# Two-layer diffusion backbone with expert retrieval on one Trainium2 core: the second part of expert selection and the building of the gate table made one stage

## The chip, the cores and the metric

The kernel runs on one core of one Trainium2 chip. The metric is device time in microseconds (us) of one execution. A core has five engines with instruction queues of their own: TensorE (PE in the rows; its weight loads are PEld), VectorE (DVE), ScalarE (ACT), GpSimd (POOL) and SyncE (SP). They wait for each other through semaphores. Sixteen DMA engines move data between HBM and the on-chip memory; here the queues of SP and POOL issue their work.

## The reference, cut to what matters

The program is two layers over 256 context and 512 latent tokens of width 1024. The change lies wholly in the routing of the PEER block that ends each layer:

```python
def peer_route(h, w_q, sub_keys):
    t = h.shape[0]
    q = (h @ w_q).reshape(t, P_HEADS, 2, P_KEY_DIM // 2).astype(F32)
    s = jnp.einsum('thpd,hpnd->thpn', q, sub_keys.astype(F32))
    sv, si = lax.top_k(s, P_TOPK)                       # first part: 16 best of 128 keys, twice per head
    cand = sv[:, :, 0, :, None] + sv[:, :, 1, None, :]  # second part, from here on
    best, ci = lax.top_k(cand.reshape(t, P_HEADS, P_TOPK * P_TOPK), P_TOPK)
    i1 = jnp.take_along_axis(si[:, :, 0], ci // P_TOPK, axis=-1)
    i2 = jnp.take_along_axis(si[:, :, 1], ci % P_TOPK, axis=-1)
    experts = (i1 * P_N_KEYS + i2).reshape(t, P_HEADS * P_TOPK)
    gates = jax.nn.softmax(best, axis=-1).reshape(t, P_HEADS * P_TOPK)
    return experts, gates
```

with 8 heads, 128 keys and 16 picks per head, so 128 picks (i1, i2, gate) for each token. The block then needs, for each token, `sum over picks of gate * gelu(h . u_tab[expert]) * v_tab[expert]` over 128 x 128 experts.

## The kernel before, in words

Activations are kept as [128 features, token]. Weights arrive as 128 x 1024 tiles in a ring of four buffers `raw` and are split into a high part by ScalarE (L1441) and a low part by VectorE (L2027), each in four slots.

**Two ways to the experts.** In each layer some tokens are gathered: GpSimd fetches the 128 rows of each such token by indirect DMA (L1397). The others are dense: all 256 expert tiles pass TensorE for them, and a table of gates says what each expert counts. Layer 0 has 320 gathered and 448 dense tokens (tokens 320 to 767), layer 1 has 192 and 320 (tokens 448 to 767). The token tile that holds the first dense token is half gathered, half dense.

**Selection, second part** (`route`, L1003, L1846, L2442): for each tile of 128 tokens (six in layer 0, four in layer 1) VectorE forms candidates, takes the best 16 per head and turns their places into two slot numbers (`front`, `positions`; some 50 operations). ScalarE spreads these over 2048 columns (`lookup`, L1864) and takes the exponentials (L1868). VectorE compares and multiplies the spread twice (L2533, L2537), TensorE sums and turns it (`key_sums`), and ScalarE copies the result to `idxT` (L1873): for each token, in a column, the first keys, the second keys and, in dense tiles, the gates of its 128 picks. For gathered tiles `turn_picks` turns the keys back into row numbers for the indirect DMAs. Between the tiles TensorE works through modulation tiles (`mod_tile`, L694): 16 matmuls each of two columns on a weight tile fresh from HBM, 24 such tiles in layer 0 and 8 in layer 1, in portions given by `MOD_AFTER`. The gathered tiles come first, then the dense ones.

**Building the gates** (`build_gates`, L1084, L1885, L2602 and L1355 to L1385), a stage of its own after selection: for each dense token two 128 x 128 matrices are made, row k of them for pick k. The first has a one in the column of the first key; the second has the gate in the column of the second key. Their product on TensorE is the token's 128 x 128 table of gates. Tokens go in groups of four. In a group VectorE writes two or three of the first matrices with one comparison (L2613) and four or three of the second with one operation each (L2616). GpSimd writes the rest of the first (L1371, after copying their keys, L1366 and L1369). ScalarE writes every eighth of the second by two steps, the distance to the key and a ramp (L1891, L1896), and copies each group's four products from PSUM to `g_buf` (L1913). After eight groups (32 tokens, a block of 2 MB) SP stores `g_buf` to HBM. There are 112 groups in layer 0 and 80 in layer 1.

**The experts** start with the tiles that were loaded and split before the gates. `g_buf` lies apart from the split buffers. ScalarE, SP and TensorE go from the last group straight to the experts. GpSimd loads the gate table back (L1388) and, once the last store has landed, issues the gathers.

## Time and profile before

| | |
|---|---|
| time, median of 3 runs | 4220.79 us (4220.4 to 4223.05) |
| span of the profiled execution, first to last instruction | 4219.0 us |
| mean granted TensorE clock in it | 0.955 of full |
| PE busy | 3869.5 us (92%) |
| DVE busy | 3528.4 us (84%) |
| ACT busy | 1945.1 us (46%) |
| POOL busy | 1105.8 us (26%) |
| DMA | 1018 MB, mean 241 GB/s |

The profiled execution has no time of its own beside its span; the span is 1.8 us below the median. In time order, layer 0 has selection's second part from 803 us, its gates from 915 us and its experts from 1072 us; in layer 1 the three begin at 3041, 3118 and 3230 us. Most of the rest of the span is the two expert stages. Two cautions: a matmul's length in the rows is a modelled end, so that the spacing of starts tells the rate; and shares of the whole span average over stages that different engines bound, so a change in one stage has to be read from that stage's rows.

### The profile page before, as it was taken

What the parts mean: (1) busy time and instruction counts of PE and PEld (TensorE: products, weight loads), DVE (VectorE), ACT (ScalarE), POOL (GpSimd) and SP (SyncE); (2) the same over time, 40 slices, a digit from 0 to 9 for tenths busy, and PEclk for the clock granted to TensorE, in tenths of its full rate; (3) what the DMA queues carried; (4) which work ended last, traced back from release to release, by engine and by line L of the source; (5) the groups of instructions that cost most, each with busy time, mean ns of one, the idle gap of its engine ahead of it and who ended that gap; (6) DMA issues with size and microseconds to landing.
All of it is one profiled execution on the core that took longest, in us unless ns stands there. A gap on an engine that the chain in (4) does not pass through costs nothing. (4 is left out here: it accounts for less than half of the span.)

```text
span 4219.0 us, 69815 instructions
## 1 busy us (share of the span) xinstructions
PE 3869.5 (92%) x23631; PEld 3337.2 (79%) x23631; DVE 3528.4 (84%) x6910; ACT 1945.1 (46%) x3599; POOL 1105.8 (26%) x1095
## 2 busy tenths in 40 slices
PE   7969989988999999999999897898868999999998
PEld 6854468877888888888888776336767999999998
DVE  5387948999799999999999966666998899999998
ACT  4367532147444444444444355654246444444443
POOL 0000000039443434434334300000046333333332
PEclk9979999869999999999999998999979999999999
DMA  5102321246899999999999821112237999999997
GB/s 194 55 17 65 89 67 46 70 123 191 326 382 364 381 364 381 370 372 370 384 366 383 333 66 46 44 45 77 68 100 247 371 369 376 369 376 369 377 368 290
DMA packets 246997, 1018.18 MB, mean 241 GB/s; under 512 B 17121, under 2 KB 115521, under 8 KB 146641
## 3 DMA queue, kind: packets, MB, share of 16 engines
q0 software_dynamic: 85296, 599.59, 36.7%
q1 hardware_dynamic: 161504, 416.31, 28.2%
q8 instruction: 82, 1.34, 0.1%
q14 instruction: 115, 0.93, 0.1%
HBM read 963.34 MB, written 52.43 MB: 241 GB/s over the span
## 5 line engine op out<-in xcount | busy, mean ns | idle before, releaser
L1397 POOL DMA_INDIRECT rows<-rows,pick_i x512 | 790.6, 1544 | 1156.5 <-DVE y_tok L2663 653.2
L525 PE MATMUL psA<-h_hi,split_hi 128*128 128x448 f32 (+3 forms) x2768 | 971.8, 351 | 88.8 <-DVE xT L2642 54.7
L2027 DVE TENSOR_TENSOR split_lo<-raw,split_hi 128x1024 fp32r<-128x1024 f32 x596 | 727.9, 1221 | 303.2 <-ACT split_hi L1441 296.8
L525 PE MATMUL psA<-h_lo,split_hi 128*128 128x448 f32 (+3 forms) x2768 | 952.1, 344 | 0.0
L525 PE MATMUL psA<-h_hi,split_lo 128*128 128x448 f32 (+3 forms) x2768 | 951.8, 344 | 0.0
L1441 ACT ACTIVATE split_hi<-raw 128x1024 fp32r<-128x1024 f32 x596 | 628.3, 1054 | 304.2 <-DMA raw<-expert_pairs 153.4
L525 PEld LDWEIGHTS psA<-h_hi,split_hi 128*128 128x128 f32 x2768 | 527.5, 191 | 165.6 <-issue 112.8
L2651 DVE CUSTOM_DVE_ANT_1 rows<-rows,h_wide 128x1024 f32<-128x1024 f32 x512 | 624.8, 1220 | 25.5 <-DMA rows<-rows,pick_i 23.4
L2663 DVE SCALAR_TENSOR_TENSOR y_tok<-rows,pick_w,y_tok 128x1024 f32<-128x1024 f32 x444 | 569.1, 1282 | 5.9
L525 PEld LDWEIGHTS psA<-h_hi,split_lo 128*128 128x128 f32 x2768 | 527.3, 190 | 35.6
L525 PEld LDWEIGHTS psA<-h_lo,split_hi 128*128 128x128 f32 x2768 | 527.9, 191 | 33.3
L1959 ACT ACTIVATE pick_w<-pick_w 128x1 f32<-128x1 f32 x512 | 103.8, 203 | 833.2 <-DVE pick_w L2651 830.9
L525 PE MATMUL psV<-W_hi,split_hi 128*128 128x448 f32 (+2 forms) x1280 | 420.7, 329 | 5.0 <-DVE W_lo L2637 5.0
L525 PE MATMUL psV<-W_lo,split_hi 128*128 128x448 f32 (+2 forms) x1280 | 417.0, 326 | 0.0
L525 PE MATMUL psV<-W_hi,split_lo 128*128 128x448 f32 (+2 forms) x1280 | 416.9, 326 | 0.0
L525 PE MATMUL psA<-W_lo,split_hi 128*128 128x448 f32 (+1 forms) x896 | 308.1, 344 | 0.0
L525 PE MATMUL psA<-W_hi,split_hi 128*128 128x448 f32 (+1 forms) x896 | 307.8, 344 | 0.0
L525 PE MATMUL psA<-W_hi,split_lo 128*128 128x448 f32 (+1 forms) x896 | 307.6, 343 | 0.0
L525 PE MATMUL psA<-onehot 128*128 128x128 f32 x1536 | 223.0, 290 | 50.0 <-POOL onehot L1371 33.1
L525 PEld LDWEIGHTS psV<-W_hi,split_hi 128*128 128x128 f32 x1280 | 241.3, 189 | 24.7 <-DVE W_lo L2637 11.8
L525 PEld LDWEIGHTS psA<-onehot 128*128 128x128 f32 x1536 | 188.8, 194 | 84.4 <-issue 82.1
L525 PEld LDWEIGHTS psV<-W_hi,split_lo 128*128 128x128 f32 x1280 | 241.7, 189 | 9.1
(344 smaller groups left out, 6321.3 us busy)
## 6 DMA issues: line engine op xcount, KB each, us to landing
raw<-expert_pairs SPq DMA_DIRECT2D x256, 1024.0 KB, 7.2
gates<-g_buf SPq DMA_DIRECT2D x22, 2048.0 KB, 8.7
raw<-tiles SPq DMA_DIRECT2D x84, 512.0 KB, 3.7
raw<-mod_tiles SPq DMA_DIRECT2D x80, 512.0 KB, 3.6
g_in<-gates POOLq DMA_DIRECT2D x32, 896.0 KB, 9.0
g_in<-gates POOLq DMA_DIRECT2D x32, 640.0 KB, 5.9
mod_w<-mod_pairs SPq DMA_DIRECT2D x8, 1024.0 KB, 19.9
rows<-rows,pick_i POOLq DMA_INDIRECT x512, 8.4
```

What stands on the lines that cost most here:

```text
L525: ins = nc.tensor.matmul(out_, lhsT, rhs, start=start, stop=stop)
L1397: nc.gpsimd.indirect_dma_start(rows[l][:, b, :], None, (rows0, rows1)[l], bass.IndirectOffsetOnAxis(pick_i[:, u:u + 1], 0))\
L1441: A(split_hi[:, n % SPLIT].rearrange("p k n -> p (k n)"), raw[:, n % RAW, :], ACT.Copy).then_inc(hi_done, 1)
L1959: A(w, w, ACT.Gelu).then_inc(act_chain, 1)
L2027: V.tensor_tensor(split_lo[:, n % SPLIT].rearrange("p k n -> p (k n)"), raw[:, n % RAW, :], split_hi[:, n % SPLIT].rearrange("p k n -> p ( ...
L2651: V.tensor_tensor_reduce(row, row, h_token(j), 1.0, 0.0, ALU.mult, ALU.add, pick_w[:, u:u + 1]).then_inc(dot_done, 1)
L2663: ins = V.scalar_tensor_tensor(y_, row, pick_w[:, u:u + 1], y_, ALU.mult, ALU.add)
```

## The change

Selection's second part and the gates become one stage in each layer, with these parts:

- The order of tiles turns round: dense tiles first, then the mixed tile, then the gathered ones (layer 0: 3, 4, 5, 2, 0, 1; layer 1: 4, 5, 3, 2).
- From the second tile on, every engine weaves groups of four tokens between the steps of selection. `paces` spreads the 112 (80) groups evenly over the tiles after the first; VectorE's `keep_pace` is called 24 times a tile (17 in the last), and the other engines stop at the marks of the calls that their own steps of selection need.
- The second matrices change. TensorE forms key minus column for four tokens with two matmuls of 512 columns (`offsets`), of a bf16 copy `second_key` that one further transposition (L1157) and one further ScalarE copy make for each dense tile. VectorE then writes all four matrices of a group with one operation on PSUM (`weigh_rows`).
- The first matrices go to GpSimd (three or two of four) and ScalarE (one or two of four, `first_rows`). GpSimd's copies of keys go.
- Of the modulation tiles of layer 0, ten now stand ahead of the first tile's key sums, and one after every seven groups from group 3 on. In layer 1 all eight stand ahead.
- `g_buf` now lies on the split buffers. The first two expert tiles are split after the gates, once the store of the last block but one has landed, and ScalarE goes on to the third and the first gelu only when the last block's store has landed as well.
- The loops over groups are written out, so the code has no register addresses there.

The diff, cut to its core:

```diff
-MOD_AFTER = ((5, 4, 4, 4, 4, 3), (2, 2, 2, 2))
+MOD_STEP = ((0,) * 10 + tuple(range(3, 3 + 7 * 14, 7)), (0,) * 8)
...
 def route_order(layer):
-    whole = [s // P for s, n in GATHERED[layer] if n == P]
-    return whole + list(range(DENSE[layer][0] // P, NTT))
+    first = -(-DENSE[layer][0] // P)
+    return list(range(first, NTT)) + [first - 1] + [s // P for s, n in GATHERED[layer] if n == P]
+CALLS = (17, 20, 22, 24)
+def paces(layer):
+    tiles, total, done, out = len(route_order(layer)), len(dense_tokens(layer)), 0, []
+    for i in range(tiles):
+        n = 0 if i == 0 else total * i // (tiles - 1) - total * (i - 1) // (tiles - 1)
+        calls = CALLS[0] if i == tiles - 1 else CALLS[-1]
+        out.append((done, n, calls, [done + n * min(c, calls) // calls for c in CALLS]))
+        done += n
+    return out
...
-    g_buf = in_r("g_buf", 16384, [P, 2, P, TB])
+    g_buf = [place("g_buf%d" % b, [P, P, TB], F32, SH + 16384 * b) for b in range(2)]
... TensorE
+            def offsets(g):
+                nc.tensor.matmul(out_, ident_b[:], minus_iota_b[:].unsqueeze(1).broadcast_to([P, 4, P]), start=True, stop=False)
+                ins = nc.tensor.matmul(out_, second_key[:, i % 2], ident_b[:, u:u + 4].unsqueeze(2).broadcast_to([P, 4, P]),
+                                       start=False, stop=True)
+                ins.then_inc(offsets_full, 1)
+            def gates_to(end):
+                while step[0] < end:
+                    modulate(g)
+                    pe.wait_ge(oh_first, seen.upto(oh_first))
+                    pe.wait_ge(oh_last, seen.upto(oh_last))
+                    pe.wait_ge(oh_ready, seen.upto(oh_ready))
+                    pe.wait_ge(psum_A_free, seen.upto(psum_A_free, 1))
+                    for j in range(4):
+                        ins = nc.tensor.matmul(psA[:, a, j * P:(j + 1) * P], onehot[:, g % 4, 1, j], onehot[:, g % 4, 0, j],
+                                               start=True, stop=True)
+                    offsets(g + 2)
+            modulate(0)
... GpSimd
+            for g, t in enumerate(dense_tokens(l)):
+                pool.wait_ge(oh_passed, base + g - 2)
+                for j in range(3 - g % 2):
+                    ins = nc.gpsimd.tensor_scalar(onehot[:, g % 4, 0, j], iota, idxT[:, 0, t + j:t + j + 1], None, ALU.is_equal)
... ScalarE
+            def first_rows(g):
+                rows_ = range(3 - g % 2, 4)
+                for n, j in enumerate(rows_):
+                    ins = A(distance[:, n], iota, ACT.Abs, bias=idxT[:, 0, t:t + 1], scale=-1.0)
+                ins.then_inc(oh_distance, 1)
+                act.wait_ge(oh_distance, seen.upto(oh_distance))
+                A(onehot[:, g % 4, 0, rows_.start:4], distance[:, 0:len(rows_)], ACT.Relu, bias=ones[:, 0:1], scale=-1.0)\
+                    .then_inc(oh_last, 1)
+                act.wait_ge(oh_last, seen.upto(oh_last))
...
+            act.wait_ge(g_stored[0], seen.n[g_stored[0]])
             split_to(EX0[l] + 2)
+            act.wait_ge(g_stored[1], seen.n[g_stored[1]])
+            act.wait_ge(g_first, 16 * (l + 1))
... VectorE
+            def weigh_rows(g):
+                dve.wait_ge(oh_passed, 3 + base + g - 2)
+                dve.wait_ge(offsets_full, base + g + 1)
+                V.scalar_tensor_tensor(onehot[:, g % 4, 1], psV[:, (f + 2) % 4 + g % 2].rearrange("p (j n) -> p j n", n=P), 0.0,
+                                       idxT[:, 2, t:t + 4].unsqueeze(2).broadcast_to([P, 4, P]), ALU.is_equal, ALU.mult).then_inc(oh_ready, 1)
...
-                    V.tensor_tensor(onehot[:, g % 4, 0, 0:n], iota.unsqueeze(1).broadcast_to([P, n, P]),
-                                    idxT[:, 0, bass.ds(t, n)].unsqueeze(2).broadcast_to([P, n, P]), ALU.is_equal)
-                    for j in range(4 - g % 2):
-                        ins = V.tensor_scalar(onehot[:, g % 4, 1, j], iota, idxT[:, 1, bass.ds(t + j, 1)],
-                                              idxT[:, 2, bass.ds(t + j, 1)], ALU.is_equal, ALU.mult)
```

What stands in a row on TensorE in layer 0 from the start of selection's second part, first before, then in the changed kernel. `c_raw,raw` are modulation tiles (eight matmuls named a tile), `lookup` the key sums of one token tile, `minus_iota_b,ident_b` and `ident_b,second_key` the two matmuls of `offsets`, `onehot` the gates of a group.

```order
L694 MATMUL psV<-c_raw,raw 128x2 x40
L525 MATMUL psA<-ident_b,lookup 128x128 x32
```

```order
L721 MATMUL psV<-c_raw,raw 128x2 x80
L1083 MATMUL psV<-ident_b,lookup 128x128 x32
L1152 MATMUL psV<-cst,gate 128x128
L1157 MATMUL psV<-cst,idxT 128x128
L1109 MATMUL psV<-minus_iota_b,ident_b 128x512
L1110 MATMUL psV<-ident_b,second_key 128x512
L1109 MATMUL psV<-minus_iota_b,ident_b 128x512
L1110 MATMUL psV<-ident_b,second_key 128x512
L1129 MATMUL psA<-onehot 128x128 x4
```

Ten modulation tiles now stand ahead of the first tile's key sums where five stood, and groups of gates follow at once, each with two matmuls of 512 columns behind it.

ScalarE within a stretch of groups, before (in the gate stage) and now (in the second tile of selection):

```order
L1891 ACTIVATE distance<-cst,idxT 128x128 [waits psum_A_free]
L1913 ACTIVATE g_buf<-psA 128x128x4 [waits psum_A_full]
L1896 ACTIVATE onehot<-distance,idxT,minus_gate 128x128 [waits oh_distance,psum_A_free]
L1913 ACTIVATE g_buf<-psA 128x128x4 [waits psum_A_full,oh_last]
```

```order
L1948 ACTIVATE g_buf_149<-psA 128x128x4 [waits psum_A_full,oh_last]
L1933 ACTIVATE distance<-cst,idxT 128x128 [waits psum_A_free]
L1933 ACTIVATE distance<-cst,idxT 128x128
L1936 ACTIVATE onehot<-distance,cst 128x256 [waits oh_distance]
L1948 ACTIVATE g_buf_149<-psA 128x128x4 [waits psum_A_full,oh_last]
L1933 ACTIVATE distance<-cst,idxT 128x128 [waits psum_A_free]
L1936 ACTIVATE onehot<-distance,cst 128x128 [waits oh_distance]
L1971 ACTIVATE lookup<-ab_f 128x2048 [waits ab_ready,oh_last]
L1948 ACTIVATE g_buf_149<-psA 128x128x4 [waits psum_A_full,ab_spread]
```

Two groups took two copies, one distance and one ramp; they now take two copies, three distances and two ramps, and the spreading of the slots stands between groups.

ScalarE at the end of the stage in layer 0, before and now:

```order
L1913 ACTIVATE g_buf<-psA 128x128x4 [waits psum_A_full,psum_A_free] x2
L1441 ACTIVATE split_hi<-raw 128x1024 [waits psum_A_free,tile_passed,raw_landed0]
L1441 ACTIVATE split_hi<-raw 128x1024 [waits tile_passed,hi_done]
L1939 ACT_TABLE_LOAD [waits u_full]
L1939 ACTIVATE gel_161<-psA 128x448 [waits hi_done]
```

```order
L1948 ACTIVATE g_buf_149<-psA 128x128x4 [waits psum_A_full,psum_A_free] x2
L1981 ACTIVATE idxT<-psV 128x2x128 [waits psum_A_free,idx_full]
L1505 ACTIVATE split<-raw 128x1024 [waits picks_turned,psum_A_full,tile_passed,raw_landed2,g_stored0]
L1505 ACTIVATE split<-raw 128x1024 [waits tile_passed,hi_done]
L1505 ACTIVATE split<-raw 128x1024 [waits raw_landed0,g_first,tile_passed,g_stored1,hi_done]
L1505 ACTIVATE split<-raw 128x1024 [waits tile_passed,hi_done]
L2008 ACT_TABLE_LOAD [waits u_full]
L2008 ACTIVATE gel_161<-psA 128x448 [waits hi_done]
```

The splits of the first two expert tiles moved behind the gates, and the third waits for `g_stored1`, the last block's store.

## Rows read from the trace of the kernel before

**Rows 1.** Window of the gate stage: length, engines' busy time, granted clock, DMA.

```profile
915.00:1072.00 157.00, 130.19 (x897) 110.17 (x898) 154.27 (x506) 117.47 (x227) 150.76 (x277) 0.97 0.64 181
```

**Rows 2.** Timeline, layer 0, selection starts: start, length, engine, line, operation.

```profile
803.45 13.71 PE L694 MATMUL psV<-c_raw,raw 128*128 128x2 f32 x80
821.08 1.90 PE L525 MATMUL psA<-ident_b,lookup 128*128 128x128 bf16 x16 [3.91 <-DVE lookup L2537]
```

**Rows 3.** Timeline of TensorE, layer 1, the modulation tiles.

```profile
3041.47 3.73 PE L694 MATMUL psV<-c_raw,raw 128*128 128x2 f32 x32
3063.96 6.83 PE L694 MATMUL psV<-c_raw,raw 128*128 128x2 f32 x32
```

**Rows 4.** Windows, three microseconds inside the first modulation tiles.

```profile
810.00:813.00 3.00, 3.00 (x16) 3.00 (x16) 2.93 (x24) 0.00 (x0) 0.00 (x0) 0.50 0.68 187
```

**Rows 5.** Timeline of ScalarE, layer 0, selection of the first tile.

```profile
815.57 1.91 ACT L1864 ACTIVATE lookup<-ab_f 128x2048 bf16<-128x2048 f32 x1 [10.90 <-DVE ab_f L2520]
817.51 0.31 ACT L1868 ACTIVATE bests<-bests 128x128 f32<-128x128 f32 x1
825.53 0.39 ACT L1873 ACTIVATE idxT<-psA 128x256 f32<-128x256 f32 x1 [5.77 <-PE psA L525]
```

**Rows 6.** Timeline of ScalarE in the gate stages of both layers.

```profile
975.81 0.49 ACT L1896 ACTIVATE onehot<-distance,idxT,minus_gate 128x128 f32<-128x128 f32 x1 [0.25 <-ACT g_buf L1913]
976.34 0.60 ACT L1913 ACTIVATE g_buf<-psA 128x512 f32<-128x512 f32 x1
977.08 0.40 ACT L1891 ACTIVATE distance<-cst,idxT 128x128 f32<-128x128 f32 x1
...
985.61 0.40 ACT L1891 ACTIVATE distance<-cst,idxT 128x128 f32<-128x128 f32 x1 [0.54 <-ACT g_buf L1913]
985.92 0.58 ACT L1913 ACTIVATE g_buf<-psA 128x512 f32<-128x512 f32 x1
...
3118.27 0.40 ACT L1891 ACTIVATE distance<-cst,idxT 128x128 f32<-128x128 f32 x1
3118.71 0.49 ACT L1896 ACTIVATE onehot<-distance,idxT,minus_gate 128x128 f32<-128x128 f32 x1
```

**Rows 7.** Tile onehot: GpSimd's instructions, ns min/median/max; then its timeline.

```profile
L1371 POOL TENSOR_SCALAR onehot<-cst,first_key x288: 595/707/1641, 914.4 to 3226.4; 128x128 f32<-128x128 f32 x144
...
979.45 1.54 POOL L1371 TENSOR_SCALAR onehot<-cst,first_key 128x128 f32<-128x128 f32 x2
```

**Rows 8.** Timeline of TensorE: weight loads of two groups, expert tile matmuls.

```profile
1067.18 0.97 PEld L525 LDWEIGHTS psA<-onehot 128*128 128x128 f32 x8 [0.28 <-issue]
1072.11 0.36 PE L525 MATMUL psA<-h_lo,split_hi 128*128 128x448 f32 x1
1072.31 0.37 PE L525 MATMUL psA<-h_hi,split_lo 128*128 128x448 f32 x1
```

**Rows 9.** Tile xT: a VectorE operation on PSUM, ns min/median/max.

```profile
L2434 DVE SCALAR_TENSOR_TENSOR xT<-psV,mod,xT x24: 474/750/752, 561.2 to 2915.8; 128x512 f32<-128x512 f32 x16, 128x256 f32<-128x256 f32 x8
```

**Rows 10.** Timeline, layer 0, from the gates to the experts.

```profile
1071.15 0.60 ACT L1913 ACTIVATE g_buf<-psA 128x512 f32<-128x512 f32 x1 [0.64 <-PE psA L525]
1071.80 0.47 PE L525 MATMUL psA<-h_hi,split_hi 128*128 128x448 f32 x1 [0.75 <-ACT g_buf L1913]
...
1092.12 0.63 DVE L2632 TENSOR_TENSOR gel<-gel,g_in 128x448 f32<-128x448 f32 x1 [2.14 <-ACT gel L1939]
1099.64 1.23 DVE L2651 CUSTOM_DVE_ANT_1 rows<-rows,h_wide 128x1024 f32<-128x1024 f32 x1 [4.59 <-DMA rows<-rows,pick_i]
```

**Rows 11.** VectorE splitting a tile (page); comparing over a spread (tile lookup).

```profile
L2027 DVE TENSOR_TENSOR split_lo<-raw,split_hi 128x1024 fp32r<-128x1024 f32 x596 | 727.9, 1221 | 303.2 <-ACT split_hi L1441 296.8
...
L2533 DVE TENSOR_TENSOR lookup<-lookup,slots_b x20: 1224/1225/1228, 818.4 to 3110.1; 128x2048 bf16<-128x2048 bf16 x20
```

**Rows 12.** Layer 1: ScalarE's timeline; then the chain of waits.

```profile
3229.86 0.60 ACT L1913 ACTIVATE g_buf<-psA 128x512 f32<-128x512 f32 x1 [0.64 <-PE psA L525]
...
3230.95 13.61 DMA gates<-g_buf
```

More of the change, by code:

```diff
@@ new lines, in route, with modulate @@
+            mod_done, step = [0], [0]
+            order, tokens = route_order(l), dense_tokens(l)
+            starts = [t0 // P for t0, _ in GATHERED[l]]
+            tiles_before = sum(len(route_order(j)) for j in range(l))
+            seconds = len(order) - sum(n == P for _, n in GATHERED[l])
+            seconds_before = seen.n[second_copied]
+            def modulate(until):
+                while mod_done[0] < MOD_NEXT[l] and MOD_STEP[l][mod_done[0]] <= until:
+                    i = mod_done[0]
+                    mod_tile(psV[:, f, 2 * i:2 * i + 2], (EX0[l] + i) % RAW)
+                    mod_done[0] += 1
@@ L1045, in key_sums, with turn_picks @@
             def key_sums(out_, two):
                 for a in range(TOPK):
-                    ins = mm(out_, lookup[:, two, :, a], ident_b[:], a == 0, a == TOPK - 1, last=True)
+                    ins = nc.tensor.matmul(out_, lookup[:, two, :, a], ident_b[:], start=a == 0, stop=a == TOPK - 1)
                 return ins
-            def turn_picks(tt):
+            def turn_picks(i):
+                if order[i] not in starts:
+                    return
                 if seen.n[picked] % len(starts):
@@ L1063, in route @@
-            order = route_order(l)
-            for i, tt in enumerate(order):
-                if i and order[i - 1] in starts:
-                    turn_picks(order[i - 1])
-                modulate(MOD_AFTER[l][i])
-                f = seen.bank(psum_A_free)
-                pe.wait_ge(psum_A_free, seen.upto(psum_A_free, 1))
-                for two in range(2):
-                    pe.wait_ge(lookup_ready, seen.upto(lookup_ready))
-                    ins = key_sums(psA[:, f, two * P:(two + 1) * P], two)
-                if tt >= first:
-                    pe.wait_ge(sel_ready, seen.upto(sel_ready))
-                    ins = nc.tensor.transpose(psA[:, f, 2 * P:3 * P], gate[:], ident)
-                ins.then_inc(psum_A_full, 1)
@@ L1301, in _ @@
             load_many(OUT0[l] + RAW, EX0[l])
[L1302 to L1318 removed]
+            route_loads(l)
             load_pairs(l, 3, EXPERT_TILES // 2)
@@ L2534, in look_up @@
                                     ALU.is_equal).then_inc(dve_chain, 1)
+                    if two == 0:
+                        keep_pace()
                     dve.wait_ge(dve_chain, seen.upto(dve_chain))
@@ L2589, in route @@
                 weights(i)
+                keep_pace()
+            assert step[0] == len(tokens)
+            take_picks(len(order) - 1)
             f = seen.bank(psum_V_full)
```

325 lines of the change are left out of this document (179 added, 146 removed).

## The prediction, made before the changed kernel ran

> **What bounds the kernel now.** I read the stages in order of time, since the change touches only selection's second part and the gates, then one engine after the other there, then the way into the experts.
>
> In the gate stage of layer 0, 157 us, VectorE is busy 154.3, GpSimd 150.8, TensorE 130.2 and ScalarE 117.5 us, and TensorE has 0.97 of its clock [rows 1]. So VectorE sets the pace at 157 / 112 groups = 1.40 us a group, with GpSimd level. Selection before it is VectorE's too: 803.5 to 913 us, 110 us for six tiles, 18 us a tile; ScalarE and TensorE mostly wait there. The stage ends with ScalarE's last copy at 1071.15 + 0.60 = 1071.75 [rows 10]; in layer 1 at 3229.86 + 0.60 = 3230.46 [rows 12]. I compare these two ends, then what follows them.
>
> **VectorE's side.** It loses 154 us a layer-0 stage and gains 112 operations of 512 columns on PSUM. The nearest row is an operation of that form and size, 0.752 us [rows 9], 84 us in all. Selection (110) and this make 194 us where 267 stood: 73 us off VectorE in layer 0, and in the same proportion (80 groups) 52 in layer 1. If VectorE set the merged stage, that would be the gain. The question is who is late next.
>
> **ScalarE, a group.** Its old rows give all the pieces [rows 6]. A copy of four products starts 0.74 us before the distance that waits for it (976.34 to 977.08). A distance starts 0.44 before the ramp that waits for it (3118.27 to 3118.71), and 0.31 before an operation that doesn't (985.61 to 985.92). A ramp of 128 columns keeps its successor 0.53 (975.81 to 976.34), of which 0.49 is its own length; the new ramp has one operand from memory less, like the distance of 0.40, so 0.44; one of 256 columns I take at 0.55. A group with one row: 0.74 + 0.44 + 0.44 = 1.62. With two: 0.74 + 0.31 + 0.44 + 0.55 = 2.04. Mean 1.83, and 1.82 is used. From below, the lengths alone (0.60 + 0.40 + 0.40, and 0.31 + 0.11 more) give 1.61; from above, every gap as after the ramp's copy (0.25, [rows 6]) gives 2.0. Each of these waits is for ScalarE's own result, so nothing fills it.
>
> **The other engines, a group.** TensorE: the gates' eight weight loads take 0.97 [rows 8]; two matmuls of 512 columns at the spacing of the 448-column ones, 0.20 x 512/448 = 0.23 each [rows 8], 0.46; a modulation tile every seven groups, 1.7 / 7 = 0.24. Together 1.67 at full clock. GpSimd: 2.5 rows a group, between its minimum of 0.595 and the 0.77 of a pair beside a VectorE that is always busy [rows 7]: 1.49 to 1.93, plus about 0.1 for the wait; I take 1.75. VectorE: 0.75 and, at 22.4 groups a tile, 18 / 22.4 = 0.80 of selection, 1.55. So ScalarE is last, and it has selection's steps besides.
>
> The Trainium skill, page "SBUF — State Buffer", section "SBUF: two separate sides", says that GpSimd and a VectorE operation with two SBUF inputs or in a two-port mode exclude each other for a whole instruction. By it GpSimd would run near 0.6 a row beside the new operation, which reads PSUM, and be shut out only by the lookups; that makes 1.55 of the 1.75. The 0.595 and the 0.77 of rows 7 fit it. Either way ScalarE is later.
>
> **ScalarE, a tile.** Two spreads at 1.91 + 0.04 = 3.9 (817.51 follows 815.57 by 1.94), the exponential 0.34, `idxT` 0.39 for two parts [rows 5], so 0.49 for three, and 0.14 behind it. A dense tile adds the copy of the second key, 0.44, behind a transposition that TensorE can only do after `idxT` was written: 0.8 of waiting. So 6.1 a dense or mixed tile, 4.8 a gathered one.
>
> **The start.** TensorE's modulation tiles stand ahead of the first key sums. Five of them took 13.71 us before [rows 2]; at 810 us TensorE is busy 3.00 of 3.00 and the granted clock is 0.50, its 1.2 GHz level [rows 4], and at that level four tiles take about 13.7, 3.41 each (two in 6.83 us, [rows 3]). Five more: 803.45 + 13.71 + 5 x 3.41 = 834.2. The key sums, 1.7 each at this clock [rows 2], the gates' turn, `idxT`, the second key and its copy follow: first rows at 840.1. Before, `idxT` of the first tile was written at 825.53 [rows 5]. VectorE, done with that tile at 824, stands at its second call of `keep_pace` until 840. VectorE's first tile, until 824, hides the first part of the ten tiles; 14 us are not hidden. In layer 1: 3041.47 + 3.73 + 6 x 3.41 = 3065.7, first rows at 3071.3, with 5.6 us of its own on the same path.
>
> The skill's page "TensorE: Matmul & The Clock Gate", section "Part 1: The HAM clock gate", has the clock set by how busy TensorE has been. By the busy column the ten tiles would stay at 2.4 GHz, take 17 us, and cost nothing beside VectorE's 22. The row at 810 us says otherwise, and the measured 0.50 decides.
>
> **Sum of the stage.** Layer 0: 840.1 + 112 x 1.82 (203.8) + 14 block borders at 0.1 (1.4) + three tiles at 6.1 and two at 4.8 (27.9) + the tail, since the last spread must still pass VectorE's two operations (2 x 1.225, [rows 11]) and the key sums while only a few copies are left (2.9) = 1076.1. Walking one tile through, ScalarE also waits about 1 us a tile for key sums that TensorE's order puts behind groups: 5 more, 1081.1. That is 9.4 later than 1071.75. Layer 1: 3071.3 + 80 x 1.82 (145.6) + 1.0 + 6.1 x 2 + 4.8 + 2.9 + 3 = 3240.8, 10.3 later than 3230.46.
>
> **Into the experts.** Before, TensorE starts the first expert tile 0.05 us after the last copy [rows 10]. Now a split stands ahead of it, ScalarE's part and VectorE's, 1.2 each at most [rows 11]: about 2.5 us. Then ScalarE stands until the last block's store has landed. The chain of layer 1 shows 13.61 us for that store, from 3230.95 on [rows 12], so it lands 14 us after the last copy. Queued behind ScalarE's wait are two splits and the first gelu, so TensorE's second expert tile starts some 16.5 us after the end, where it started 7.2 after it, 9 later. But VectorE waits for the first gathered rows anyway: the second dot product came 27.9 us after the end (1099.64), of which 4.59 were spent waiting, and VectorE's third product, behind TensorE's third tile, at 20.4 (1092.12) [rows 10]. With 9 to 11 more that product is at 30 to 31, some 5 past where the rows would let VectorE go on. I take 5.5 a layer; nothing if the rows come later still, 11 if all of it stays.
>
> Total: 9.4 + 10.3 + 11 = 30.7. On the span of 4219.0 that is 4249.7; the median of the runs is 1.8 above that span, so 4251.5, say 4252 us.
>
> **Rivals.**
>
> *ScalarE is cheaper than its old gaps, and the stage ends earlier.* Code without register addresses could close the gaps; then TensorE's 1.67 and GpSimd's 1.75 bound. At 1.67 a group: 192 x 0.15 = 29 us off, the 8 of waiting gone, 4215; with the store's wait hidden too, 4204. The mechanism decides for faster from a step below 1.66 us, where 4252 falls under 4221. For it: VectorE's 125 us really go. Against: a gap of 0.04 behind a distance in straight code is already in my sum. 0.15.
>
> *GpSimd and the interleaving.* If VectorE's selection operations shut GpSimd out as in the old gates, 2.5 x 0.77 + 0.1 = 2.03 a group, and GpSimd, which may run only three groups ahead, cannot use ScalarE's spreads to catch up: 192 x 0.13 = 25 more with the interlocking, 4277. For it: the 0.77. Against: the new operation has one SBUF input. 0.20.
>
> *TensorE falls to 1.2 GHz inside the stage.* A group is then 2 x 1.43 + 0.48 = 3.3, against 1.82: if it held throughout, 192 x 1.5 = 290 us, 4540; if it holds about 4 us after each of ScalarE's pauses, eight tiles by some 2 to 4 us, 4275. For it: 0.50 while modulation tiles run [rows 4], and these now stand between groups. Against: 0.97 in the gate stage at a smaller load [rows 1]. 0.07, nearly all of it in the mild form.
>
> *It evens out.* No waiting inside the tiles (8 less) and the store's wait wholly hidden (11 less): 4233, and with a step of 1.75 4220. 0.10.
>
> **Chances.** Forecast 0.48 (own range 4236 to 4268), the rivals 0.15, 0.20, 0.07 and 0.10. Range for 8 in 10: 4208 to 4296. A measurement of this kernel tells 0.2%, 8.4 us, from no change. Faster by more: 0.15. Within: 0.12, from the even case and the forecast's low end. Slower: 0.73.
>
> **What would show it.** In the profile after: first `onehot` of layer 0 on ScalarE near 840 with VectorE idle 14 us before its first operation on PSUM; ScalarE above 90% busy or in its own waits from there, copies 1.8 us apart in the mean; VectorE's idle time spread over the stage, released by TensorE; the last copy near 1080 and 3239; and 8 to 11 us of idle TensorE behind the first expert tile, released by ScalarE, which the store released. The forecast is wrong if copies come nearer 1.6 apart, if GpSimd never idles while ScalarE does, or if the granted clock inside the stage is well under 0.9.

## The result, and the profile after

The changed kernel takes 4244.8 us (median of 4 runs, 4232.0 to 4248.6) where the kernel before took 4221.2 beside it: ratio 1.0052, 95% interval [1.0036, 1.0067], 0.5% slower. The prediction said 4252, slower, in a range of 4208 to 4296; that is 31 us more than before, where the runs show 24. A second set of 6 runs against 25 gave 1.0052 again, [1.0040, 1.0065], or 22 us.

The first two lines are the head of the page of the changed kernel.

```profile
span 4246.1 us, 68139 instructions
PE 3926.4 (92%) x24022; PEld 3354.2 (79%) x24022; DVE 3395.3 (80%) x6240; ACT 2055.8 (48%) x3892; POOL 1146.6 (27%) x1095
```

VectorE lost 133 us of work (3528.4 before), ScalarE gained 111, TensorE 57, and the span grew by 27. Next, windows of the changed kernel (columns as in [rows 1]): the first stands in its ten modulation tiles, the second is the stretch of [rows 1].

```profile
812.00:830.00 18.00, 18.00 (x86) 18.00 (x86) 15.05 (x68) 4.13 (x3) 0.00 (x0) 0.50 0.48 161
915.00:1072.00 157.00, 136.07 (x1022) 110.62 (x1020) 106.06 (x352) 140.77 (x288) 119.33 (x190) 0.99 0.56 165
```

In the second, VectorE went from 154 to 106 us and is no bound any more; ScalarE went from 117 to 141 of 157 and is the busiest engine. TensorE keeps 0.99 of its clock there. Over the whole stage, 842 to 1072 us, it has 0.95.

The start of the rows in layer 0, on TensorE (columns as in [rows 2]):

```profile
805.77 31.45 PE L721 MATMUL psV<-c_raw,raw 128*128 128x2 f32 x160
837.08 3.59 PE L1083 MATMUL psV<-ident_b,lookup 128*128 128x128 bf16 x32
```

and on ScalarE from the same stretch on, then two groups of its steady state:

```profile
820.29 1.91 ACT L1971 ACTIVATE lookup<-ab_f 128x2048 bf16<-128x2048 f32 x1
840.98 0.49 ACT L1981 ACTIVATE idxT<-psV 128x384 f32<-128x384 f32 x1 [18.78 <-PE psV L1152]
842.10 0.28 ACT L1986 ACTIVATE second_key<-psV 128x128 bf16<-128x128 f32 x1 [0.63 <-PE psV L1157]
842.41 0.40 ACT L1933 ACTIVATE distance<-cst,idxT 128x128 f32<-128x128 f32 x1
...
855.84 0.60 ACT L1948 ACTIVATE g_buf<-psA 128x512 f32<-128x512 f32 x1
856.47 0.69 ACT L1933 ACTIVATE distance<-cst,idxT 128x128 f32<-128x128 f32 x2
857.20 0.51 ACT L1936 ACTIVATE onehot<-distance,cst 128x256 f32<-128x256 f32 x1
857.74 0.60 ACT L1948 ACTIVATE g_buf<-psA 128x512 f32<-128x512 f32 x1
858.37 0.40 ACT L1933 ACTIVATE distance<-cst,idxT 128x128 f32<-128x128 f32 x1
858.80 0.40 ACT L1936 ACTIVATE onehot<-distance,cst 128x128 f32<-128x128 f32 x1
859.24 0.60 ACT L1948 ACTIVATE g_buf<-psA 128x512 f32<-128x512 f32 x1
```

The ten tiles take 31.45 us without a gap, and ScalarE waits 18.78 us for what stands behind them. In the steady state ScalarE runs without a wait: 1.90 us a group with two rows, 1.50 with one, 1.70 in the mean. What it waits for in the stage of layer 0 (engine, line, what for: us in total, times, longest), and what GpSimd and VectorE wait for:

```profile
ACT g_buf L1948 <- PE psA L1129: 8.1, 4, 5.2
ACT idxT L1981 <- PE psV L1152: 5.5, 3, 4.1
ACT second_key L1986 <- PE psV L1157: 5.2, 4, 2.7
ACT lookup L1971 <- DVE ab_f L2624: 3.6, 2, 2.6
ACT idxT L1981 <- PE psV L1083: 1.5, 1, 1.5
```

```profile
POOL onehot L1442 <- PE psA L1129: 48.6, 37, 4.8
DVE onehot L2555 <- PE psV L1110: 89.6, 83, 15.9
```

GpSimd idles 49 us and VectorE 90 while ScalarE loses 24, of 238 from its first row to its last copy. TensorE waits longest for ScalarE's rows (842 to 1072 us):

```profile
PE psA L1129 <- ACT onehot L1936: 16.6, 10, 3.1
```

The way into the experts on ScalarE, against [rows 10]:

```profile
1079.95 0.60 ACT L1948 ACTIVATE g_buf<-psA 128x512 f32<-128x512 f32 x1 [5.23 <-PE psA L1129]
1080.66 0.38 ACT L1981 ACTIVATE idxT<-psV 128x256 f32<-128x256 f32 x1
1081.50 2.14 ACT L1505 ACTIVATE split<-raw 128x1024 fp32r<-128x1024 f32 x2 [0.45 <-PEq L1162]
1095.19 2.15 ACT L1505 ACTIVATE split<-raw 128x1024 fp32r<-128x1024 f32 x2 [11.55 <-DMA gates<-g_buf]
1097.36 1.28 ACT L2008 ACT_TABLE_LOAD   x1
1098.65 0.54 ACT L2008 ACTIVATE gel<-psA 128x448 f32<-128x448 f32 x1
```

TensorE's first expert tile starts at 1084.48, its second, which needs that gelu, at 1099.34. In layer 1 the chain that ended last goes the same way, through the last block's store and then the splits and the gelu to TensorE's second expert tile; two of its pieces:

```profile
3252.36 13.08 DMA gates<-g_buf
3269.56 5.48 PE psA L552 x24
```

**Where the time went.** I cut the spans at instructions that both kernels have, with two traces of each (the second traces are the runs "again" and "before, again" below). The six stretches add up to the span. "h_wide" is its last copy ahead of a layer's selection.

| stretch, us | before | changed | mean difference | predicted |
|---|---|---|---|---|
| start to h_wide, layer 0 | 803.6, 802.5 | 806.0, 804.4 | +2.2 | 0 |
| to the end of the last copy of gates | 268.2, 267.0 | 274.6, 271.5 | +5.5 | +9.4 |
| to the last update of layer 0 | 1354.5, 1348.5 | 1357.8, 1358.6 | +6.7 | +5.5 |
| to h_wide, layer 1 (nothing edited) | 615.4, 615.6 | 625.1, 624.6 | +9.4 | 0 |
| to the end of the last copy of gates | 188.8, 187.9 | 188.4, 188.2 | 0.0 | +10.3 |
| to the end | 988.5, 987.8 | 994.2, 994.2 | +6.1 | +5.5 |

So 18 of the 30 us between these traces lie where I expected 31, and 12 lie in stretches that the change doesn't touch. The runs differ by less than these traces, by 22 to 24 us. The row "to the last update of layer 0" is uncertain: the kernel before has 1354.5 and 1348.5 there, and 1348.3 in a third trace ("5 us later" below), so that its own traces lie as far apart as the difference. In the last row each kernel agrees with itself within 0.7 us.

### The profile page after: what moved, and what is told of

The parts are those of the page before. It is cut to its first block and busy times, and to the rows that moved or that the text cites. A ratio compares the mean times of both kernels' runs of the same rounds, so it can differ in the third digit from the quotient of the medians.

```text
span 4246.1 us, 68139 instructions
## 1 busy us (share of the span) xinstructions
PE 3926.4 (92%) x24022; PEld 3354.2 (79%) x24022; DVE 3395.3 (80%) x6240; ACT 2055.8 (48%) x3892; POOL 1146.6 (27%) x1095
## 5 line engine op out<-in xcount | busy, mean ns | idle before, releaser
L552 PE MATMUL psA<-h_hi,split 128*128 128x448 f32 (+3 forms) x5536 | 1495.8, 348 | 97.7 <-DVE xT L2735 50.0
L552 PEld LDWEIGHTS psA<-h_hi,split 128*128 128x128 f32 x5536 | 999.4, 190 | 212.2 <-issue 124.5
L2095 DVE TENSOR_TENSOR split<-raw,split 128x1024 fp32r<-128x1024 f32 x596 | 726.9, 1220 | 318.2 <-ACT split L1505 310.3
L552 PE MATMUL psA<-h_lo,split 128*128 128x448 f32 (+3 forms) x2768 | 952.1, 344 | 0.0
L1505 ACT ACTIVATE split<-raw 128x1024 fp32r<-128x1024 f32 x596 | 628.1, 1054 | 330.5 <-DMA raw<-expert_pairs 147.7
L552 PE MATMUL psV<-W_hi,split 128*128 128x320 f32 (+3 forms) x2560 | 669.6, 327 | 3.7 <-DVE W_lo L2730 3.7
L2744 DVE CUSTOM_DVE_ANT_1 rows<-rows,h_wide 128x1024 f32<-128x1024 f32 x512 | 623.9, 1219 | 12.2 <-DMA rows<-rows,pick_i 9.8
L552 PEld LDWEIGHTS psA<-h_lo,split 128*128 128x128 f32 x2768 | 528.1, 191 | 35.0
L552 PE MATMUL psA<-W_hi,split 128*128 128x448 f32 (+1 forms) x1792 | 513.6, 342 | 0.0
L552 PEld LDWEIGHTS psV<-W_hi,split 128*128 128x128 f32 x2560 | 452.0, 189 | 30.5 <-DVE W_lo L2730 8.9
L552 PE MATMUL psV<-W_lo,split 128*128 128x448 f32 (+2 forms) x1280 | 417.2, 326 | 0.0
L1129 PE MATMUL psA<-onehot 128*128 128x128 f32 x1536 | 223.1, 291 | 41.8 <-ACT onehot L1936 26.1
```

The source lines that it names most:

```text
L552: ins = nc.tensor.matmul(out_, lhsT, rhs, start=start, stop=stop)
L1129: ins = nc.tensor.matmul(psA[:, a, j * P:(j + 1) * P], onehot[:, g % 4, 1, j], onehot[:, g % 4, 0, j], start=True, stop=True)
L1505: A(split_hi[:, n % SPLIT].rearrange("p k n -> p (k n)"), raw[:, n % RAW, :], ACT.Copy).then_inc(hi_done, 1)
L2095: V.tensor_tensor(split_lo[:, n % SPLIT].rearrange("p k n -> p (k n)"), raw[:, n % RAW, :], split_hi[:, n % SPLIT].rearrange("p k n -> p ( ...
L2744: V.tensor_tensor_reduce(row, row, h_token(j), 1.0, 0.0, ALU.mult, ALU.add, pick_w[:, u:u + 1]).then_inc(dot_done, 1)
```

## Experiments

Each ratio is to runs of the kernel before on the same chip; 0.001 is 4.2 us. All are edits of the changed kernel unless it is said otherwise.

**Again.** Nothing is edited.

> The changed kernel once more, nothing edited, to see what of its 27 us stands in the same place each time. In its first trace, against the trace before, the last copy of the gates in layer 0 is 8.8 us later, of which 2.3 stood there already when the stage began; the last update of layer 0's tokens is 12.1 later; the last copy of h_wide in layer 1 is 21.8 later, and between these two no instruction was changed; the end is 27.1 later. Theory A: the 9.7 us of the unchanged middle of layer 1 are TensorE's clock (granted 0.79 where it was 1.00 for 40 us), which falls differently from run to run: then this trace has the stages of selection and gates as before within 1 us (from the last copy of h_wide to the last copy of the gates 275 us in layer 0, 188 in layer 1), and the middle somewhere between 611 and 621 us, with the total following it, 4230 to 4249. Theory B: the changed kernel shifts the middle for good: it is 621 us again.

1.0052 [1.0040, 1.0065], 4230.2 to 4244.4. The stages are as expected but for 3 us in layer 0 (271.5), and the middle of layer 1 is 624.6: B for this pair, whose first trace had 625.1 (the 621 of the expectation doesn't fit its own 9.7 us above 615.4). The clock in the stretch concerned (columns as above), of the kernel before:

```profile
2676.00:2701.00 25.00, 21.57 (x61) 9.22 (x62) 14.79 (x20) 14.97 (x22) 0.00 (x0) 1.00 0.15 45
```

and of this run, the same distance behind layer 0's last update:

```profile
2684.00:2709.00 25.00, 21.38 (x46) 8.28 (x44) 11.88 (x18) 12.17 (x18) 0.00 (x0) 0.66 0.12 42
```

TensorE is as busy in both, does 46 matmuls instead of 61, and has a granted clock of 0.66 instead of 1.00. In the timelines the same four matmuls, first before, then in this run, take nearly twice the time:

```profile
2676.99 1.56 PE L525 MATMUL psV<-kn,qn 96*128 96x512 f32 x4 [1.12 <-DVE small L2333]
2691.81 2.93 PE L552 MATMUL psV<-kn,qn 96*128 96x512 f32 x4 [1.12 <-DVE small L2401]
```

The code from the first `q_sq` matmul ahead of them to the next `bq,w_uq` takes 12.2 us before (2672.87 to 2685.04) and 18.8 here (2685.13 to 2703.95), though the piece of code just ahead of it took 10.2 us in both. So 6.6 us of the 9 stand in this one piece, which the one trace has at 2.4 GHz and the other at 1.2.

**Before, again** (the kernel before, a second trace).

> The kernel before once more, for a second trace. Four of five traces of the changed kernel and its relatives have TensorE's granted clock at 0.61 to 0.86 in the eleventh 25 us after layer 0's last update, where the trace before has 1.00, and 621 to 625 us from there to the last copy of h_wide in layer 1, where it has 615.4; one (616.1) has not. Theory A (it falls by run, not by kernel): this trace may show either, anything from 611 to 626 us. Theory B (the kernel before has the short middle always): 615 to 616 again.

4211.1 us, middle 615.6: B once more, for the kernel before.

**One row of ScalarE's to VectorE.**

```
-                rows_ = range(3 - g % 2, 4)          # ScalarE
+                rows_ = range(3, 4)
+                if g % 2:                            # VectorE, in weigh_rows
+                    V.tensor_tensor(onehot[:, g % 4, 0, 2:3], iota..., idxT[:, 0, t + 2:t + 3]..., ALU.is_equal)
```

> VectorE makes the second of the two first-key rows that ScalarE had in every second group (128x128, 96 rows); ScalarE is left with one distance and a ramp of 128 columns in every group. Theory A (ScalarE bounds the stage): its pair of groups falls from 3.40 by about 0.4 us, until TensorE's 1.67 us a group or GpSimd's 1.6 holds it: 10 to 25 us less in all, 4220 to 4235. Theory B (the engines wait for each other, TensorE and GpSimd as near as ScalarE): below 5 us. Theory C (VectorE is near the bound, and its new operation has two operands in SBUF, so that GpSimd stands meanwhile): 96 x 0.3 us more, some of it on the path, 4250 to 4270, with GpSimd's rows above their 0.6 us.

1.0000 [0.9992, 1.0009]: 0.0052, 22 us less. The stages are 259.7 and 177.1 us, 11.8 and 11.1 shorter than in the run "again". ScalarE, from this run's timeline:

```profile
850.17 0.60 ACT L1948 ACTIVATE g_buf<-psA 128x512 f32<-128x512 f32 x1
850.80 0.40 ACT L1933 ACTIVATE distance<-cst,idxT 128x128 f32<-128x128 f32 x1
851.23 0.40 ACT L1936 ACTIVATE onehot<-distance,cst 128x128 f32<-128x128 f32 x1
851.67 0.60 ACT L1948 ACTIVATE g_buf<-psA 128x512 f32<-128x512 f32 x1
```

Every group without a wait is 1.50 us, so 96 x 0.40 = 38 us of steps went and 23 of them came out at the stages' ends. A.

**One row of GpSimd's to VectorE**, the same operation on VectorE, in the other groups.

```
-                for j in range(3 - g % 2):           # GpSimd
+                for j in range(2):
+                if g % 2 == 0:                       # VectorE, in weigh_rows: row 2 as above
```

> The counterpart of the run in which VectorE took ScalarE's second row: here VectorE makes the third of GpSimd's three first-key rows in every second group (the same 96 operations on VectorE, each in the groups in which ScalarE has one row), and ScalarE keeps its two. Theory A (ScalarE bounds, GpSimd waits 45 us for TensorE in layer 0's stage and has room): no gain, 4240 to 4246. Theory B (GpSimd is the late one, kept from its port by VectorE's selection): 10 to 25 us less, as ScalarE's row gave: 4217 to 4232.

1.0051 [1.0038, 1.0064]: nothing. GpSimd's waits in 842 to 1062 us grew from 45.1 (run "again") to

```profile
POOL onehot L1442 <- PE psA L1129: 73.4, 64, 4.8
```

A. These two runs together show which engine bounds: the same number of operations, 96, on VectorE, 22 us gained if ScalarE is relieved and none if GpSimd is.

**Modulation tiles spread.**

```
-MOD_STEP = ((0,) * 10 + tuple(range(3, 3 + 7 * 14, 7)), (0,) * 8)
+MOD_STEP = ((0,) * 5 + tuple(range(2, 2 + 5 * 19, 5)), (0,) * 2 + tuple(range(10, 70, 10)))
```

> Of the modulation tiles five instead of ten stand ahead of layer 0's first key sums and two instead of eight ahead of layer 1's; the others stand between groups, one every five (layer 0) or ten (layer 1). Theory A (the one on record: the start is on the path, and ScalarE bounds from there): the first distance of layer 0 comes 13 us earlier (842 to 829), that of layer 1 5 us earlier, the moved tiles are hidden in TensorE's waits, and the last copies move by the same: 4245 - 18 = 4227 us. Theory B (TensorE is level with ScalarE inside the stage): the 5 and 6 tiles cost about 1.75 us each between groups, 19 us, and nothing is gained: 4245. Theory C (VectorE's selection between the groups sets the stage's length, 18 us a tile and the calls of keep_pace): the start moves but the end by less than half, 4237.

1.0023 [1.0014, 1.0032]: 0.0029, 12 us less. The first distance, counted from h_wide, comes 12 us earlier in layer 0 (827.19, 23.7 behind it instead of 35.7) and 5.3 in layer 1; the last copies come 7.2 and 3.3 earlier. So the start is on the path, as A says, but of 17 us only 10.5 arrive at the end: in layer 0 ScalarE's wait for VectorE's `ab_f` grew from 3.6 to 9.9 us, by 1.2 at the second tile (3.83 for 2.63) and by 4.8 at the fourth and fifth (1.40 and 3.38, where "again" has none). That much of C holds; why VectorE's selection comes late there is not shown.

**The first gelu ahead of the wait for the store.**

```
+            gelu(0, 0)
             act.wait_ge(g_stored[1], seen.n[g_stored[1]])
             act.wait_ge(g_first, 16 * (l + 1))
             split_to(EX0[l] + 4)
```

> ScalarE does the first gelu of the experts before it waits for the last block's store; the splits that need the store's room stay behind that wait. Theory A (the one on record: the wait holds up TensorE's second expert tile by 9 us, of which 5.5 a layer stay): the second expert tile starts 6 to 7 us earlier (about 8 instead of 15 us after the first), and the total falls by what the first trace shows between the last copy of the gates and the end of each layer, 3.3 + 5.7 = 9 us: 4236. Theory B (the gathered rows set the pace there and the wait is covered): TensorE's tile is earlier, VectorE's first accumulation is where it was, and the total stays at 4245.

1.0032 [1.0021, 1.0042]: 0.0020, 8 us less, though this interval and that of "again" just overlap. ScalarE's timeline:

```profile
1074.95 2.14 ACT L1505 ACTIVATE split<-raw 128x1024 fp32r<-128x1024 f32 x2 [0.36 <-PEq L1162]
1085.32 1.28 ACT L2006 ACT_TABLE_LOAD   x1 [8.23 <-PE psA L552]
1086.61 0.54 ACT L2006 ACTIVATE gel<-psA 128x448 f32<-128x448 f32 x1
1088.84 2.15 ACT L1505 ACTIVATE split<-raw 128x1024 fp32r<-128x1024 f32 x2 [1.68 <-DMA gates<-g_buf]
```

The wait for the store is 1.68 instead of 11.55 us; the second expert tile starts 9.3 behind the first instead of 14.9. From the last copy to the layer's end it is 1349.8 us in layer 0 (1352.9 in a second trace; 1358.2 in the mean of the changed kernel's two traces) and 991.0 in layer 1 (994.2). A. Over all traces the way from the last copy to the layer's end bears it out: in layer 0 it is 1350.4 us in the mean of the three traces of the kernel before, 1357.0 in the six with the gelu behind the wait and 1350.5 in the five with it ahead, whatever else was edited; in layer 1 988.2, 993.5 and 990.7. So the edit gives back nearly all of it in layer 0 and about half in layer 1. That the rest is the two pairs of splits and what follows them is an inference; no run takes them away.

**The kernel with the early gelu, again.** Nothing else is edited.

> The kernel with the first gelu ahead of the wait once more, for a second trace. Of the traces so far the five without TensorE's differences have 615.4 to 617.0 us from layer 0's last update to layer 1's last copy of h_wide, the eight with them 616.1 to 627.0, and this kernel had the 616.1. Theory A (each run takes one length or another, whatever the kernel): this trace may as well show 621 to 627. Theory B (a kernel has its own length): 616 again, as the two traces of the kernel before and the two of the changed one agree with each other within 0.5 us.

4244.1 us, where the kernel before took 4216.2 beside it: in this one execution no gain is left. The middle is 627.3 where it was 616.1, the stage of layer 0 276.8 where it was 271.6: A. One kernel can have either length, and a single pair of traces doesn't tell whose the 9.4 us are. Over the 14 traces of this study the middle is 615.4 to 617.0 us in the five whose kernel has no differences by TensorE, and 616.1 to 627.3 in the nine whose kernel has them. The length goes with the clock in the eleventh 25 us behind layer 0's last update: the granted clock is 0.59 to 0.66 in the six traces of 624 us and more, 0.86 in the two of 618 and 621, and 0.93 or 1.00 in the six of 617 and less.

**The kernel before, 5 us later.** VectorE's copy of `si_b` runs six times instead of once ahead of layer 0's selection.

> The kernel before, with VectorE's copy of si_b done six times instead of once at the start of layer 0's selection: 5 x 1.0 us more, and nothing else. It moves all that follows by about 5 us and tests whether the unchanged middle of layer 1 gets longer because it starts at another time. Theory A (the length depends on where TensorE's clock stands, so on the time of arrival): the middle leaves 615.5 us, for 618 to 625. Theory B (it goes with the kernel's code or with the order ahead of it, not with the time): 615 to 616 a third time, and 5 us more in all.

4221.6 us. The last copy of the gates is 6.5 later than in the first trace of the kernel before, but layer 0's last update is at 2426.6 us, where that had it at 2426.3, because the way there is 1348.3 us, like the 1348.5 of "before, again", and not 1354.5. The middle is 617.0, 1.5 longer. Against the first trace the time of arrival didn't change, so the run doesn't test what it was made for. Other traces do, and speak against theory A: the two of the kernel before arrive 8.3 us apart (2426.3 and 2418.0) and have 615.4 and 615.6; "weighing from SBUF, spread and gelu" arrives at 2409.4 and "the three edits together" at 2409.8, and they have 616.3 and 624.5.

**VectorE weighs the rows from SBUF**, one by one as before the change; TensorE forms no differences.

```
-                nc.tensor.matmul(out_, ident_b[:], minus_iota_b[:]..., start=True, stop=False)
-                ins = nc.tensor.matmul(out_, second_key[:, i % 2], ident_b[:, u:u + 4]..., start=False, stop=True)
-                V.scalar_tensor_tensor(onehot[:, g % 4, 1], psV[...], 0.0, idxT[:, 2, t:t + 4]..., ALU.is_equal, ALU.mult)
+                for j in range(4):
+                    V.tensor_scalar(onehot[:, g % 4, 1, j], iota, idxT[:, 1, t + j:t + j + 1], idxT[:, 2, t + j:t + j + 1],
+                                    ALU.is_equal, ALU.mult)
```

> The differences by TensorE and the operation on PSUM are taken out; VectorE weighs the four rows of a group one by one from SBUF, as the kernel before did (four operations of 0.336 us), and all else stays as in the changed kernel. Theory A (the operation on PSUM is what makes room for the interleaving): VectorE has 1.34 + 0.80 of selection = 2.15 us a group, so it bounds in ScalarE's place: layer 0's stage ends at 824 + 90 + 112 x 1.34 + the waits at either end of each tile = 1075 to 1095, layer 1's likewise 0 to 12 us later than now, 4245 to 4275. Theory B (the interleaving itself sets the length, by its waits): 4242, no change. Theory C (VectorE's operations, now all in SBUF, keep GpSimd from its rows, 0.77 and more each): 4280 or more.

1.0015 [1.0006, 1.0024]: 0.0037, 16 us less, so all three theories fall. The stages are 264.8 and 185.8 us, 6.7 and 2.4 shorter than in "again". The window 842 to 1062 us and the row on VectorE's operation of this kernel:

```profile
842.00:1062.00 220.00, 164.66 (x1260) 153.10 (x1260) 201.97 (x843) 198.87 (x407) 181.86 (x275) 0.91 0.54 159
```

```profile
L2553 DVE TENSOR_SCALAR onehot<-cst,idxT x768: 319/341/495, 839.4 to 3212.6; 128x128 f32<-128x128 f32 x192
L1439 POOL TENSOR_SCALAR onehot<-cst,idxT x480: 593/603/1734, 838.5 to 3211.6; 128x128 f32<-128x128 f32 x160
```

and of the run "again":

```profile
842.00:1062.00 220.00, 197.11 (x1466) 163.04 (x1465) 146.39 (x504) 192.28 (x399) 171.99 (x276) 0.97 0.53 156
```

VectorE is 92% busy and still not last: ScalarE does more in the same time (198.9 against 192.3). TensorE has 32 us less to do, and ScalarE's waits for it in layer 0's stage (for `idxT`, the second key and the gates) fall from 18.0 to 12.6 us. GpSimd's rows stay at 0.603 us in the median, so C is out; but the engine is busy 10 us longer with as many instructions (181.9 against 172.0), and TensorE now waits as long for GpSimd's rows (22.3 us) as for ScalarE's (20.0). So the three engines come out nearly level here.

**The three edits together** (spread, gelu, ScalarE's row).

> The three edits together: fewer modulation tiles ahead of the first key sums, the first gelu ahead of the wait for the store, and VectorE's row in every second group. Against 4242.0 us they gave 13.6, 12.8 and 25.6 us alone. Theory A (different stretches of one path: start, way into the experts, ScalarE's step): they add up, 52 us: 4190. Theory B (with ScalarE's step shortened, the modulation tiles that now stand between groups bind TensorE, which had 1.67 us a group by my sum): 11 tiles by 1.75 are lost again: 4207.

0.9967 [0.9953, 0.9980], 0.0085 or 36 us less than the changed kernel, where the single gains (0.0052 + 0.0029 + 0.0020) make 0.0101 or 43. By the sums on record it is B: A's 4190 us is 0.9938 of the kernel before as it ran then (4216.4), outside the interval, and B's 4207 is 0.9978, inside. By the ratios A would be 0.9951, just outside too, but its terms have intervals of about 0.001 themselves. So at most a small part of the gains is lost together, and that the modulation tiles are the reason, as B has it, is not shown.

**Weighing from SBUF, spread and gelu.**

> The kernel in which VectorE weighs the rows one by one from SBUF (no differences by TensorE), with the two edits besides that spread the modulation tiles and put the first gelu ahead of the wait; ScalarE keeps its two rows. By the ratios to the kernel before so far: 1.0015 for the weighing, 0.0029 and 0.0020 less for the two edits. Theory A (the three act on different stretches): 0.9966, about 4205 us. Theory B (VectorE, 202 of 220 us busy with the weighing, is the bound there, so that an earlier start of the rows gives nothing behind it): only the gelu's 0.0020 stay: 0.9995, about 4217.

0.9973 [0.9962, 0.9985], against 0.9966 expected of A and 0.9995 of B: A. The edits add up here.

**The three edits, with TensorE's differences in every second group only.**

```
+                if g % 2 == 0:        # TensorE, in offsets: no difference
+                    return
+                if g % 2 == 0:        # VectorE, in weigh_rows: four rows from SBUF as above
```

> The three edits together (0.9967), with the differences by TensorE in every second group only; in the others VectorE weighs the four rows from SBUF. Per pair of groups TensorE has 0.44 us less, VectorE 0.65 more; in the trace of the three together TensorE is busy 196 and VectorE 158 of 220 us. Theory A (TensorE's own work in the stage has become the last one behind ScalarE's): both stages end earlier, 5 to 12 us in all: 0.994 to 0.9955. Theory B (ScalarE's waits for VectorE's ab_f, 16.5 us there, show that VectorE is late already): 0.997 to 1.000, slower than the three.

0.9950 [0.9936, 0.9963], 4195.4 us: the fastest kernel of the study, 0.5% faster than the kernel before and 1% faster than the changed one. The interval overlaps that of "three"; the stages are the shortest of all, 252.2 and 175.0 us where "three" has 256.1 and 178.9. A is the better account; in layer 0, where traces of one kernel differ by 3 to 5 us, one trace of each is thin. Its window:

```profile
842.00:1062.00 220.00, 186.83 (x1400) 165.14 (x1400) 180.16 (x692) 170.58 (x335) 165.83 (x258) 0.90 0.59 174
```

The four engines are within 21 us of each other, where the changed kernel has VectorE 51 us below TensorE.

## Why the prediction came out, and where it did not

*Slower, and by what mechanism: right.* ScalarE became the bound once the rows began, VectorE's saving bought nothing, and the start and the wait for the store cost time. ScalarE's second row, the start and the wait were each taken away alone and gave time back. One thing I read too simply: in the old gate stage VectorE was busiest, but TensorE's waits there (915 to 1072 us) are 22.2 us for GpSimd's rows, 53 times, and 0.3 for VectorE's. The two were level, and the change relieved both.

*The start of the rows: right.* Predicted 840.1 in layer 0; it is 842.41 in a trace that was 2.3 us late at h_wide already. The ten tiles run at 1.2 GHz (0.50 granted, 18.00 of 18.00 us busy), 31.45 us in all where I had 13.7 + 17.1 = 30.8. In layer 1 the first rows came 27.4 us behind h_wide, 2.2 sooner than the 29.6 of my sum. The Trainium skill, "TensorE: Matmul & The Clock Gate", "Part 1: The HAM clock gate", which ties the clock to how busy TensorE is, would by the busy column have left them at 2.4 GHz; the trace again disagrees.

*ScalarE's step: too large.* I took 1.82 us a group from the old rows' gaps; it is 1.70. The copy hands over after 0.63 us instead of the 0.74 of [rows 6], and the pair of rows costs 1.90 instead of 2.04. That is 112 x 0.12 = 13 us in layer 0 and 80 x 0.12 = 10 in layer 1. It is the term that made my layer 1 stage 10 us longer than before; in the traces it is level, so that this part of the forecast, 10.3 us, is wrong. The 1.70 lies between the 1.8 I forecast and the 1.6 that I named as the sign of being wrong.

*The waits inside: too small.* In layer 0, 238.1 us from first row to last copy are 112 x 1.695 = 190 of steps, 24 of ScalarE's work for five tiles, and 24 of waits. My sum had 204, 28 with the waits for the second keys, 1 of block borders, and 8 of other waits: 241. The two errors nearly cancel. All but 3.6 us of the waits are for TensorE, and 5.23 us of them are the tail behind the last lookups, where I had 2.9. My rival "ScalarE is cheaper" had the size of the step almost right and was wrong that the waits would vanish with it.

*GpSimd: right to rank it behind.* It waits 49 us for TensorE, and relieving it gives nothing. The port shows where VectorE has two operands in SBUF: GpSimd's median row is 0.605 us, but two of them take 2.69 beside VectorE's two lookup operations at 885.98 and 887.23 us:

```profile
886.29 2.69 POOL L1442 TENSOR_SCALAR onehot<-cst,idxT 128x128 f32<-128x128 f32 x2 [0.80 <-PE psA L1129]
```

That is as the Trainium skill's page "SBUF — State Buffer", section "SBUF: two separate sides", has it, by which one of the two engines waits then for the other's whole instruction. The interleaving rival falls.

*TensorE at 1.2 GHz inside the stage: the mild form is there.* Around the change to the third tile the pairs of 512-column matmuls start 0.42 us apart (884.21 and 884.63) instead of 0.22 (889.48 and 889.70), and the granted clock of the stage is 0.95. What it cost isn't separated from the waits for TensorE.

*Into the experts: right.* 5.5 us a layer predicted, 6.7 and 6.1 measured, the first uncertain by some 6. The path is the one I described: the second expert tile starts 18.8 us behind the last copy (16.5 predicted), with TensorE idle 7.8 us for the gelu, VectorE's third product comes 31.9 behind it (30 to 31), and the second dot product 33.6 instead of 27.9, no longer waiting for its rows. With the gelu ahead the product comes at 26.1 and VectorE waits for rows again, 1.42 us.

*VectorE's operation on PSUM: right in size (0.69 against 0.75), wrong in what it is worth.* I never asked what TensorE's half of it costs beyond its 0.46 us of throughput. The run without it is faster by 0.0037. Its stages are 9.1 us shorter, and ScalarE waits 5.4 us less for TensorE in layer 0; so part of it is that ScalarE waits for what TensorE does behind these matmuls.

*The total is partly luck.* The edited stretches gave 18 us, not 31, mostly because the steps were sized too long in layer 1. Some 12 us more lie in stretches with no edited instruction, 9.4 of them in the middle of layer 1, where TensorE's granted clock dips for longer in these traces. The ratio over all runs contains them, and so the forecast of the total looks better than its terms.

**Open.** Whether the longer middle belongs to the change. The kernel with the early gelu showed 616 and 627 in two traces, so it varies by run; but the five traces of kernels without TensorE's differences have 615.4 to 617.0, and of nine with them eight have 618 or more. The time of arrival is no such cause, by the traces above. A cause by which matmuls in the stages would lengthen a stretch 1600 us later was not found, and a trace or two of a kernel don't separate it from chance. Nor is it shown how much of the 16 us of "weighing from SBUF" comes from there: its trace has 9.1 us in the stages and 8.3 in the middle.

## What to carry to other kernels

When stages are merged, work out the step of every engine in the merged loop first, and take from the one that comes out last; relieving the engines that bound the old stages bought nothing here. Moving work to TensorE even cost some 9 us in the two stages, since the new bound waits for TensorE at every tile. Ask of each load that is put ahead of the first product, and of each instruction behind a wait for a store, whether it needs to be there: these two placements cost 12 and 8 us in the runs, and small edits gave them back. And compare stretch by stretch with two traces of each kernel before giving a difference a cause.

## What the runs showed that I had not expected

An engine that is 92% busy (VectorE, 202 of 220 us) need not be the bound where two chains of its work interleave: the stage was shorter than with VectorE at 67% (146 of 220).

ScalarE's handover between steps that wait for each other is 0.03 to 0.04 us, the copy from PSUM included (0.60 long, 0.63 apart), but for the copy that ends a block (859.24 in the changed kernel's trace: 0.71 to the next step). The old loop, with register addresses, had 0.74 behind a copy; that the addresses are the reason was not tested alone.

The granted clock can differ at the same busy time and in the same code: 21.6 and 21.4 us of 25 busy with 1.00 and 0.66, and four matmuls of 512 columns in 1.56 or 2.93 us, behind 10.2 us of work that took as long in both.
